# A hybrid decoder layer on eight cores: three down blocks converted in memory, the last gate blocks kept, the last adds and stores on other engines

### What is the reference?

```
h    = rmsnorm(x); q,k,v,u = h @ w_in            # rope on q and k
attn = sliding-window attention with sinks (128 wide)
pool = trailing means of u over 2/4/8/16 positions minus u, mapped per group
x   += rmsnorm(concat(rmsnorm(attn), rmsnorm(pool)) @ w_out)
x   += rmsnorm(square(relu(rmsnorm(x) @ w_up)) @ w_down)     # 1024 -> 4096 -> 1024
x   += sigmoid(x @ w_gate + b) * (pe @ w_ple)
```

### Which lines change?

The list MEM gains `("down", 5)`, so five blocks (1 MB each as bfloat16, 2 MB as float32) are converted from memory to memory in place of four. The gate blocks of group 5 are taken out of the list of blocks: its products read the ring buffers that hold those of group 4. The last add of group 5 (`th` onto the residual) moves from GpSimd to VectorE, and the stores of `y` for that group from GpSimd's queue to the sync engine's, with signals of their own (`s_yl`, `d_yl`). PLAN has new numbers throughout; most shift a little and a few change places, of which one is shown.

```diff
-SPLIT = {"up": 16, "re": 16, "down": 8, "gate": 4, "tn": 4, "ct": 4}
+SPLIT = {"up": 16, "re": 16, "down": 8, "gate": 4, "tn": 4, "ct": 4, "cm": 5}
...
-    return out + [("cm", 0, 4)]
+    return out + [("cm", 0, 5)]
...
-    ("m3", 0, 0): (1742.37, 2.3), ("m4", 0, 0): (1772.98, 1.3),
-    ("ue", 1, 0): (1764.29, 0.28),
+    ("m3", 0, 0): (1744.1, 2.3), ("m4", 0, 0): (1764.37, 0.12),
+    ("ue", 1, 0): (1764.77, 0.24),
...
-    MEM = [("down", 6), ("down", 7), ("gate", 0), ("gate", 1)]
+    MEM = [("down", 5), ("down", 6), ("down", 7), ("gate", 0), ("gate", 1)]
...
-              if k in ("out", "up", "down", "gate") and b % 4 == 0]
+              if k in ("out", "up", "down", "gate") and b % 4 == 0 and (k, g) != ("gate", NG - 1)]
+    assert blocks[-2:] == [("gate", NG - 2, 0), ("gate", NG - 2, 1)]
...
-    d_y = signal("d_y", [(g, c) for g in range(NG) for c in range(0, 8, 2)], 16)
+    d_y = signal("d_y", [(g, c) for g in range(NG - 1) for c in range(0, 8, 2)], 16)
+    d_yl = signal("d_yl", list(range(0, 8, 2)), 16)
...
-    s_y = signal("y", pieces("tn"))
+    s_y = signal("y", [ev for ev in pieces("tn") if ev[0] < NG - 1])
+    tn_list = pieces("tn")
+    s_yl = signal("yl", [ev for ev in pieces("tn") if ev[0] == NG - 1])
...
+    def y_of(g):
+        return s_yl if g == NG - 1 else s_y
...
                 elif kind == "gate":
-                    buf = ring_wait(("gate", g, i // 4))
+                    buf = ring_wait(("gate", min(g, NG - 2), i // 4))
...
                     if n >= 2:
-                        e.wait_ge(s_y.sem, s_y.at[pieces("tn")[n - 2]])
+                        e.wait_ge(y_of(tn_list[n - 2][0]).sem, y_of(tn_list[n - 2][0]).at[tn_list[n - 2]])
...
                     e.scalar_tensor_tensor(out=t, in0=t, scalar=1.0, in1=ps[:, mlp_bank(("ple", g, i)), 0:M], op0=ALU.add,
                                            op1=ALU.mult).then_inc(s_mul.sem, 1)
+                    if g == NG - 1:
+                        e.wait_ge(s_mul.sem, s_mul.at[g, i])
+                        e.wait_ge(s_x3b.sem, s_x3b.at[g, i])
+                        v = v8(ff_of(g), M)[:, i, :]
+                        e.tensor_tensor(out=v, in0=v, in1=t, op=ALU.add).then_inc(s_yl.sem, 1)
...
-                elif kind == "tn":
+                elif kind == "tn" and g < NG - 1:
                     e.wait_ge(s_mul.sem, s_mul.at[g, i])
...
+                elif (kind, g) == ("tn", NG - 1) and i % 2:
+                    M = NC[g]
+                    e.wait_ge(s_yl.sem, s_yl.at[g, i])
+                    e.dma_start(out=y[:, XOFF[g] + (i - 1) * M:XOFF[g] + (i + 1) * M],
+                                in_=ff_of(g)[:, (i - 1) * M:(i + 1) * M]).then_inc(d_yl.sem, 16)
```

More of the change, by code:

```diff
@@ L69, in families @@
     out += [(kind, 0, 1) for kind in ("esk", "pwp", "wpl", "wpp", "so", "old", "tbs", "tbc")]
-    return out + [("cm", 0, 4)]
+    return out + [("cm", 0, 5)]
 PLAN = {
-    ("tab", 0, 0): (141.7, 0.0), ("xm", 0, 0): (292.72, 0.0), ("xr", 0, 0): (-85.58, 0.0), ("v", 0, 0): (727.27, 0.0),
-    ("ve", 0, 0): (148.11, 0.0), ("k", 0, 0): (624.09, 0.0), ("kr", 0, 0): (198.29, 0.0), ("cmP", 0, 0): (835.32, 0.0),
-    ("cpr", 0, 0): (179.69, 0.0), ("cmA", 0, 0): (1366.95, 0.0), ("car", 0, 0): (1689.17, 0.0),
[3 rows of a table removed]
@@ L80 @@
-    ("ue", 0, 0): (102.15, 2.51), ("pool", 0, 0): (211.61, 1.01), ("pmm", 0, 0): (769.07, 0.11),
[4 rows of a table removed]
-    ("xb", 0, 0): (3664.72, 5.38), ("gate", 0, 0): (3682.65, 0.23), ("gate", 0, 1): (3690.44, 0.03),
[5 rows of a table removed]
[L91 to L100, removed]
[3 rows of a table removed]
@@ L104 @@
-    ("pool", 1, 0): (1854.26, 0.03), ("pmm", 1, 0): (2200.55, 0.97), ("pe", 1, 0): (2013.87, 1.51),
[4 rows of a table removed]
-    ("gate", 1, 0): (4957.58, 0.33), ("gate", 1, 1): (4965.2, 3.43), ("tn", 1, 0): (4668.76, 0.62),
[5 rows of a table removed]
[L115 to L118, removed]
@@ L119 @@
-    ("cmA", 2, 0): (3456.54, 0.0), ("car", 2, 0): (3434.03, 0.0), ("m2", 2, 0): (3489.86, 0.0),
[3 rows of a table removed]
-    ("pool", 2, 0): (2815.99, 4.83), ("pmm", 2, 0): (3153.85, 0.24), ("pe", 2, 0): (2944.12, 2.57),
[4 rows of a table removed]
-    ("gate", 2, 0): (5665.22, 0.78), ("gate", 2, 1): (5735.72, 1.55), ("tn", 2, 0): (5731.73, 0.73),
[5 rows of a table removed]
-    ("down", 2, 1): (5255.75, 2.75), ("down", 2, 2): (5277.99, 2.31), ("down", 2, 3): (5308.73, 1.91),
-    ("tab", 3, 0): (3951.53, 0.0), ("xm", 3, 0): (3743.57, 0.0), ("xr", 3, 0): (4097.92, 0.0),
@@ L136 @@
-    ("v", 3, 0): (4240.36, 0.0), ("ve", 3, 0): (4283.07, 0.0), ("k", 3, 0): (4162.27, 0.0),
-    ("kr", 3, 0): (4097.16, 0.0), ("cmP", 3, 0): (4359.9, 0.0), ("cpr", 3, 0): (4324.62, 0.0),
-    ("cmA", 3, 0): (4374.1, 0.0), ("car", 3, 0): (4397.77, 0.0), ("m2", 3, 0): (4973.89, 0.0),
[3 rows of a table removed]
-    ("pool", 3, 0): (4171.38, 1.13), ("pmm", 3, 0): (4302.57, 6.03), ("pe", 3, 0): (4298.75, 2.43),
[4 rows of a table removed]
-    ("gate", 3, 0): (7481.43, 3.6), ("gate", 3, 1): (7583.1, 0.08), ("tn", 3, 0): (6856.09, 1.39),
[5 rows of a table removed]
-    ("down", 3, 1): (6403.16, 7.24), ("down", 3, 2): (6487.04, 5.89), ("down", 3, 3): (6694.79, 0.82),
@@ L154 @@
-    ("tab", 4, 0): (4935.04, 0.0), ("xm", 4, 0): (5084.67, 0.0), ("xr", 4, 0): (5080.46, 0.0),
-    ("v", 4, 0): (5186.45, 0.0), ("ve", 4, 0): (5197.9, 0.0), ("k", 4, 0): (5157.32, 0.0),
-    ("kr", 4, 0): (5192.14, 0.0), ("cmP", 4, 0): (5284.6, 0.0), ("cpr", 4, 0): (5256.82, 0.0),
-    ("cmA", 4, 0): (5343.14, 0.0), ("car", 4, 0): (5484.47, 0.0), ("m2", 4, 0): (5754.1, 0.0),
[3 rows of a table removed]
-    ("pool", 4, 0): (5205.74, 1.07), ("pmm", 4, 0): (5267.26, 3.4), ("pe", 4, 0): (5215.46, 5.52),
[4 rows of a table removed]
-    ("gate", 4, 0): (8584.49, 1.02), ("gate", 4, 1): (8907.29, 0.42), ("tn", 4, 0): (8400.06, 3.41),
[5 rows of a table removed]
@@ L172 @@
-    ("down", 4, 1): (7891.98, 1.41), ("down", 4, 2): (7909.12, 0.15), ("down", 4, 3): (7931.83, 0.56),
-    ("tab", 5, 0): (6114.53, 0.0), ("xm", 5, 0): (5929.21, 0.0), ("xr", 5, 0): (6045.27, 0.0),
-    ("v", 5, 0): (6370.42, 0.0), ("ve", 5, 0): (6438.23, 0.0), ("k", 5, 0): (6035.34, 0.0),
-    ("kr", 5, 0): (6194.65, 0.0), ("cmP", 5, 0): (6579.82, 0.0), ("cpr", 5, 0): (6536.65, 0.0),
-    ("cmA", 5, 0): (6761.12, 0.0), ("car", 5, 0): (6668.26, 0.0), ("m2", 5, 0): (7645.47, 0.0),
[3 rows of a table removed]
-    ("pool", 5, 0): (6329.83, 1.27), ("pmm", 5, 0): (6484.36, 3.35), ("pe", 5, 0): (6452.82, 0.11),
[4 rows of a table removed]
@@ L185 @@
-    ("gate", 5, 0): (9143.81, 3.8), ("gate", 5, 1): (9287.78, 0.0), ("tn", 5, 0): (9016.34, 0.15),
[5 rows of a table removed]
-    ("down", 5, 1): (8202.48, 0.02), ("down", 5, 2): (8231.25, 0.4), ("down", 5, 3): (8310.37, 1.08),
+    ("tab", 0, 0): (141.37, 0.0), ("xm", 0, 0): (281.28, 0.0), ("xr", 0, 0): (-85.34, 0.0), ("v", 0, 0): (727.16, 0.0),
+    ("ve", 0, 0): (146.96, 0.0), ("k", 0, 0): (648.77, 0.0), ("kr", 0, 0): (207.77, 0.0), ("cmP", 0, 0): (841.07, 0.0),
+    ("cpr", 0, 0): (179.36, 0.0), ("cmA", 0, 0): (1368.84, 0.0), ("car", 0, 0): (1690.92, 0.0),
[3 rows of a table added]
@@ new lines @@
+    ("ue", 0, 0): (101.83, 2.51), ("pool", 0, 0): (211.29, 1.01), ("pmm", 0, 0): (766.93, 0.11),
[4 rows of a table added]
+    ("xb", 0, 0): (3665.6, 5.38), ("gate", 0, 0): (3683.19, 0.23), ("gate", 0, 1): (3691.29, 0.04),
[5 rows of a table added]
+    ("down", 0, 0): (3212.16, 15.63), ("down", 0, 1): (3446.22, 4.67), ("down", 0, 2): (3496.6, 0.02),
+    ("down", 0, 3): (3497.47, 0.05), ("hs", 0, 0): (-168.53, 0.0), ("hm", 0, 0): (477.38, 0.0),
+    ("hx", 0, 0): (-52.83, 0.0), ("hh", 0, 0): (92.89, 0.0), ("hkr", 0, 0): (186.95, 0.0),
+    ("esk", 0, 0): (616.18, 0.0), ("pwp", 0, 0): (234.97, 0.0), ("wpl", 0, 0): (2171.69, 0.0),
@@ new lines @@
+    ("wpp", 0, 0): (3691.85, 0.0), ("so", 0, 0): (2130.84, 0.0), ("old", 0, 0): (8348.9, 0.0),
+    ("tbs", 0, 0): (91.84, 0.0), ("tbc", 0, 0): (94.77, 0.0), ("cm", 0, 0): (1727.95, 0.65),
+    ("tab", 1, 0): (1669.86, 0.0), ("xm", 1, 0): (964.45, 0.0), ("xr", 1, 0): (1425.83, 0.0),
+    ("v", 1, 0): (2039.18, 0.0), ("ve", 1, 0): (1942.47, 0.0), ("k", 1, 0): (1875.84, 0.0),
+    ("kr", 1, 0): (1784.23, 0.0), ("cmP", 1, 0): (2223.92, 0.0), ("cpr", 1, 0): (2067.09, 0.0),
+    ("cmA", 1, 0): (2245.2, 0.0), ("car", 1, 0): (2133.86, 0.0), ("m2", 1, 0): (2703.36, 0.0),
[3 rows of a table added]
@@ new lines @@
+    ("pool", 1, 0): (1854.75, 0.03), ("pmm", 1, 0): (2201.04, 0.97), ("pe", 1, 0): (2014.64, 1.51),
[4 rows of a table added]
+    ("gate", 1, 0): (4961.85, 0.38), ("gate", 1, 1): (4969.39, 3.38), ("tn", 1, 0): (4671.38, 0.62),
[5 rows of a table added]
+    ("down", 1, 1): (4294.04, 3.36), ("down", 1, 2): (4318.38, 5.73), ("down", 1, 3): (4365.57, 0.16),
+    ("tab", 2, 0): (2703.47, 0.0), ("xm", 2, 0): (2369.64, 0.0), ("xr", 2, 0): (2455.67, 0.0),
+    ("v", 2, 0): (2852.4, 0.0), ("ve", 2, 0): (2842.39, 0.0), ("k", 2, 0): (2739.2, 0.0), ("kr", 2, 0): (2811.12, 0.0),
```

(19 more changed lines are left out.)

### Where does the old version spend its time?

The page is one execution under the profiler, slowest core; times in us unless marked ns, Lnnn a source line. Parts: engine busy times, 40 slices in busy tenths (PEclk is TensorE's granted clock), DMA queues, the critical chain, the costliest instruction groups (busy, mean ns, idle before and its releaser), DMA issues.

```text
span 919.6 us, 17323 instructions; the slowest of 8 cores (912.1 to 919.6 us)
## 1 busy us (share of the span) xinstructions
PE 803.4 (87%) x5136; PEld 470.9 (51%) x5136; DVE 439.3 (48%) x900; ACT 407.7 (44%) x851; POOL 395.8 (43%) x464
## 2 busy tenths in 40 slices
PE   1655946799787999999899999899999999999985
PEld 0231522356344555655456555456655556668853
DVE  3783795479441154763453593325753334113121
ACT  3146435553543355245555255654354634224342
POOL 4035476156514846024684233654332813210554
PEclk9875886999989999999999999999999999999997
DMA  8999596699878577514586514585435475568993
GB/s 150 179 220 233 132 158 92 189 167 233 217 224 208 219 236 257 204 47 149 184 275 226 184 47 144 185 267 216 160 101 206 172 230 203 207 204 300 288 222 155
DMA packets 28329, 176.79 MB, mean 192 GB/s; under 512 B 4528, under 2 KB 5808, under 8 KB 9904
## 3 DMA queue, kind: packets, MB, share of 16 engines
q1 hardware_dynamic: 20656, 139.63, 44.3%
q0 software_dynamic: 7296, 35.98, 22.5%
q10 hardware_dynamic: 288, 0.08, 0.1%
HBM read 176.00 MB, written 32.90 MB: 227 GB/s over the span
## 4 chain that ended last, share of the span: by engine, by line
PE 74%; DVE 7%; DMA 5%; issue 5%; ACT 4%; POOL 4%; DVEq 0%; POOLq 0%; ACTq 0%; SPq 0%
PE ps L849 25%; PE ps L834 24%; PE ps L814 5%; PE ps L656 3%; PE ps L860 3%; PE ps L670 3%; PE ps L625 3%; POOL accP L615 2%; DMA ring<-scr_gate 2%; PE ps L726 2%; DMA xH<-xin 2%; PE ps L753 1%; DMA ring<-scr_dn 1%; PE ps L776 1%; DVE rt L1233 1%
## 5 line engine op out<-in xcount | busy, mean ns | idle before, releaser
L849 PE MATMUL ps<-h1T,ring 128*128 128x384 bf16 (+1 forms) x1536 | 247.7, 320 | 1.0 <-DMA ring<-scr_dn 1.0
L834 PE MATMUL ps<-rot,ring 128*128 128x384 bf16 (+1 forms) x1440 | 223.0, 316 | 0.2
L849 PEld LDWEIGHTS ps<-h1T,ring 128*128 128x128 bf16 x1536 | 148.8, 98 | 97.0 <-issue 16.7
L834 PEld LDWEIGHTS ps<-rot,ring 128*128 128x128 bf16 x1440 | 140.6, 98 | 81.5 <-issue 2.4
L1341 DVE TENSOR_TENSOR h1T<-hr 128x384 bf16<-128x384 bf16 (+1 forms) x192 | 84.4, 452 | 161.5 <-ACT hr L1035 160.8
L1035 ACT ACTIVATE hr<-ps 128x384 bf16<-128x384 f32 (+1 forms) x192 | 89.8, 472 | 110.6 <-PE ps L834 76.1
L615 POOL TENSOR_TENSOR accP<-accP,sq 128x384 f32<-128x384 f32 (+1 forms) x102 | 99.5, 976 | 66.8 <-ACT sq L888 53.6
L615 POOL TENSOR_TENSOR accB<-accB,sq 128x384 f32<-128x384 f32 (+1 forms) x42 | 41.2, 981 | 196.2 <-ACT sq L888 194.8
L860 PE MATMUL ps<-rot,ring 128*128 128x384 bf16 (+1 forms) x384 | 70.3, 325 | 5.9 <-DMA ring<-scr_gate 2.1
L1429 POOL TENSOR_TENSOR xbuf<-xbuf,mixb 128x384 f32<-128x384 f32 (+1 forms) x48 | 46.6, 1004 | 47.4 <-DVE mixb L1321 47.4
L1352 DVE SCALAR_TENSOR_TENSOR th<-th,ps 128x384 f32<-128x384 f32 (+1 forms) x48 | 25.6, 532 | 80.3 <-ACT th L1065 80.2
(11 more groups left out here) (184 smaller groups left out, 987.7 us busy)
## 6 DMA issues: line engine op xcount, KB each, us to landing
ring<-scr_dn SPq DMA_DIRECT2D x42, 1024.0 KB, 5.1
ring<-scr_up SPq DMA_DIRECT2D x40, 1024.0 KB, 5.3
ring<-scr_gate SPq DMA_DIRECT2D x12, 1024.0 KB, 5.2
ring<-scr_out SPq DMA_DIRECT2D x9, 1024.0 KB, 4.9
y<-ff POOLq DMA_DIRECT2D x20, 384.0 KB, 5.0
xbuf<-xin SPq DMA_DIRECT2D x4, 1536.0 KB, 9.3
ring<-w_down POOLq DMA_DIRECT2D x6, 1024.0 KB, 11.9
scr_dn<-ring SPq DMA_DIRECT2D x6, 1024.0 KB, 6.0
```

The source lines that it names most:

```text
L834: last = e.matmul(ps[:, mlp_bank((kind, g, i)), 0:M], lhsT=buf[:, k * 512 + (i % 4) * 128:k * 512 + (i % 4) * 128 + 128], rhs=rot_of(g, M) ...
L849: last = e.matmul(ps[:, bank, 0:M], lhsT=buf[:, k * 128:(k + 1) * 128], rhs=h1T[:, k, 0:M], start=(k == 0), stop=(k == 31))
```

### What were the times without the change?

| | before |
|---|---|
| median of 3 runs (lowest to highest) | 921.03 us (918.54 to 943.13) |
| the profiled execution's time | 921.17 us |
| its span, the slowest core (7) | 919.6 us |
| spans of the 8 cores | 912.1 to 919.6 us |
| mean granted TensorE clock, core 7 | 0.945 of full speed |
| busy: TensorE, VectorE, ScalarE, GpSimd | 803.4, 439.3, 407.7, 395.8 us |
| chain that ended last: TensorE, VectorE, transfers | 74%, 7%, 5% |
| transfers between 110 and 150 us | share 1.02 of the 16 engines, 150 GB/s |

### What was expected?

The prediction took TensorE to bound most of the span (busy 87%, 74% of the chain of waits). Gains of 1.9 (gate wait), 1.3 (last adds and stores) and 0.3 us (new order) sum to 3.5: 921.0 to 917.5 us, range 913.5 to 921.5.

### What happened to the run time?

Run time went down by 1.2%.

| | before | after |
|---|---|---|
| median of 4 runs each (lowest to highest) | 920.17 us (918.54 to 943.13) | 907.23 us (906.79 to 909.54) |
| ratio, 95% interval | | 0.9875 [0.9855, 0.9895] |
| profiled execution, time and slowest span | 921.17, 919.6 us | 907.07, 905.5 us |
| spans of the 8 cores | 912.1 to 919.6 us | 902.3 to 905.5 us |

By the ratio the kernel is 11.5 us faster (9.7 to 13.3), where 3.5 us were forecast.

The account below looks back on a forecast made before the run.

Parts of the forecast that it names:

- The third down block in memory: Front, 110 to 300 us: one conversion fewer through the ring is worth 0, as TensorE waited for no weights there.
- The traffic of 3 MB more at 110 us: Front: the converted block's extra 3 MB, while the transfer engines are full, was counted as 0.
- The last stores leave 1.0 us earlier: Tail: with VectorE adding and the sync engine issuing, the last store goes out at about 912.5 instead of 913.54 us.
- the adds no longer queue behind GpSimd's issues: Tail: the eight adds of the last group stop queueing behind GpSimd's issues, some 0.3 us more.
- The wait for the last gate block: Tail: the last group's gate products waited 2.11 us for their weight block; keeping the blocks saves 1.9 us.
- The new order of squares and evictions: Front: squares of the residual go ahead of most pooling evictions; gain 0.3 us, bounded by GpSimd's 1.58 us idle.
- The strongest way to the other side: Front: delayed evictions push the pooling sums and normalisation back some 5 us, giving about 923 us; no separate chance given.

### Why was the prediction wrong?

The forecast was a gain of 3.5 us (917.5 us, in a range of 913.5 to 921.5); measured were 11.5 us (907.2 us). The main cause of the measured outcome is that GpSimd was relieved twice: of the conversion of down block 5 through the ring, which alone took the kernel from 922.9 to 915.5 us, and of the adds and stores of the last group, which alone took it from 922.9 to 916.8 us. The first freed the sums of squares that TensorE waited for, the second let GpSimd's closing DRAIN run beside the others' work.

- *The third down block in memory was counted as 0, because TensorE waited for no weights between 110 and 300 us.* This is the step that failed first. It looked for the cost of a transfer in waits for its data. The cost lay in the wait to issue it: GpSimd stood 4.57 us at 278 us for a ring buffer to come free, with the seven sums of squares behind it in its queue, and TensorE waited 5.3 us for those sums and had half clock (1.2 GHz) for 3.4 to 6.8 us from about the end of that wait. Both rows were in the trace before (TensorE waiting for accP 5.3 us, GpSimd waiting for TensorE 4.6 us). The stretch from the fourth to the sixth block of group 0's down products, in which this lies, took 30.0 us before in the median; with the block moved and nothing else it took 24.0 us on every core, and in the changed kernel 24.9 us. With the changed kernel and only GpSimd's wait put back, it was 27.8 us: 2.9 us for the queue that stood still. The rest of the 5.1 us between before and after, 2.2 us, is a wait of TensorE 0.8 us longer still (GpSimd's issue of the conversion takes 0.5 us) and more products at half clock (6.2 us of them in place of 3.4).
- *The traffic of 3 MB more at 110 us costs nothing.* No cost shows: the first down products start at 236.9 us in both, and with only the block moved at 238.1 us, within the 236.9 to 238.5 us of the kernels that don't move it.
- *The last stores leave 1.0 us earlier and the adds no longer queue behind GpSimd's issues, 0.3 us: 1.3 us.* Right as to the store, which left 0.9 us sooner after the last product (1.7 against 2.6 us), and mis-sized as to the tail, from TensorE's last product to the end of the span, which went from 8.7 to 4.0 us. This is the second step that failed. The sum ended with the store's issue and took what follows as the same. But GpSimd closes with a DRAIN of 5.88 us that starts when its last instruction goes out, and in the kernel before this ended 3.5 us after the store was confirmed. With the stores alone moved the tail was 7.1 us and the drain 5.74 us; with the adds moved too it was 4.0 us. So the move of the adds, put at 0.3 us, was worth 3.1 us, and not for the speed of an add.
- *The wait for the last gate block goes, 1.9 us.* Right on the core read, the slowest one, and on two others (3.4 to 3.6 us between two products instead of 1.8), zero on five. The profile of one core was taken for all. What it brings to the kernel's time was not measured apart.
- *The new order of squares and evictions gains 0.3 us, or loses up to 5 us.* TensorE's product of the summed squares came 0.9 us earlier (131.7 to 130.8 us, medians), TensorE's longest wait of that stretch fell from 7.5 to 3.7 us on seven cores of eight, and the first up product started 1.0 us earlier, but the last one of the group came at 233.2 us in both. Neither way.
- *The strongest way to the other side, 923 us by late pooling sums,* did not happen: the first up product of every group started earlier than before.

### What carries over to other kernels?

An instruction that waits for a free buffer before it issues a transfer delays whatever stands behind it in its engine's queue; a look at who waits for the data doesn't find it, a look at what the engine has to do next does. It costs time only where another engine runs out of work for it. Here a wait of 4.57 us at 278 us held up TensorE, while one of 5.05 us at 191 us did not, as TensorE had 5.4 us of other products to do. Read such a wait on TensorE together with the granted clock behind it, since a few microseconds at half clock come on top. And where GpSimd's closing DRAIN is as long as here, let GpSimd finish first: what an engine does in closing is part of the span, so a sum for the tail goes to the last record of every engine, not to the last store.

### What did the runs show of the hardware?

- GpSimd's closing DRAIN (at the end of the kernel's `nc.Block()`) took 5.88 us with a store as its last instruction and 5.74 us with an add, where it ended last, and 5.25 to 6.44 us where it ran beside the others' work. The sync engine's took 0.007 us, TensorE's 0.44 to 1.08, ScalarE's 0.49 and VectorE's 0.44 us, the last three including the end of their own last instruction. What GpSimd does in that time no run shows.
- A pause of TensorE of 5.3 us went with 6.8 us at half clock on six cores and 3.4 us on two; one of 4.5 us (3.8 to 4.5 over the cores) with 3.4 us on all eight; one of 2.4 us with none on all eight (with the block moved alone), or with 3.4 us on four cores of eight (the changed kernel). So the length of the pause alone does not decide it; what else does, these runs leave open.
